# FFN: sample tokens as the stationary operand in the Strassen pairs, first down operands prepared during the pairs, last two down groups in one round

## What was changed

1. `sample` takes the tokens as the stationary operand and both 128-column blocks of weights as one moving operand: 24 matmuls of 256 columns in place of 48 of 128. The result has tokens on the partitions, so after each up pair two transposes and a ScalarE copy turn it back before it is stored.
2. The order in a pair becomes P1, P6, P7, P2, sample, P5, P4, P3, the operands are made in a matching order, and one semaphore counts all low parts.
3. The hidden operands of down group 0 are loaded and split during pairs 8 to 11 and 19, in the part of the activation buffers that no product reads any more. Four buffer places serve the other groups, and down weights of group 8 get a third place.
4. Down groups 9 and 10 share a round: 12 matmuls go into a bank before it is added to x, so there are 10 rounds of 18 additions.

```diff
-    STEPS = {name: i + 1 for i, name in enumerate(("P1", "P6", "P2", "tail", "P7", "P5", "P4", "P3"))}
+    STEPS = {name: i + 1 for i, name in enumerate(("P1", "P6", "P7", "P2", "tail", "P5", "P4", "P3"))}
...
-    MAKING = ("T2", "B11", "B21", "B12", "T3", "T1", "T4", "B22")
+    MAKING = ("T2", "T3", "B11", "B21", "B12", "T1", "T4", "B22")
...
+    ROUNDS = [(n,) for n in range(G - 2)] + [(G - 2, G - 1)]
+    FIRST_ROWS = 4
+    FIRST_AT = 8
...
-        wd = (mem.w1h[:, :], mem.w0[:, 0, :])
-        self.dh, self.dl = ([m[:, part * n:(part + 1) * n].rearrange("p (f n) -> p f n", f=FG) for m in wd] for part in range(2))
+        wd = (mem.w1h[:, :], mem.w1l[:, :], mem.w0[:, 0, :])
+        sets = [m[:, :].rearrange("p (t f n) -> p t f n", t=2, f=FG) for m in wd]
+        self.down_set = [sets[2] if n == self.G - 3 else sets[n % 2] for n in range(self.G)]
+        self.both = w0[:, 0:KC * CB].rearrange("p (f h t k n) -> p f h t k n", f=FG, h=2, t=2, k=self.HALF)
+        n = FG * P
+        self.first_tail = [m[:, CB + i * n:CB + (i + 1) * n].rearrange("p (f n) -> p f n", f=FG) for m, i in ((mem.gain_r, 0), (mem.gain_r, 1), (mem.gain, 1))]
...
+    def low_made(self, q, x):
+        return self.ready, len(self.MAKING) * q + self.MAKING.index(x) + 1
...
+    def hidden_rows(self, n):
+
+        rows = slice((n + 1) % 4 * FG, ((n + 1) % 4 + 1) * FG)
         return self.mem.xth[:, rows, :], self.mem.xtl[:, rows, :], self.mem.hidden_in[:, rows, :]
+
+    def first_rows(self, i):
+
+        return [m[:, i, CB:SEQ] for m in (self.mem.xth, self.mem.xtl, self.mem.hidden_in)]
+
+    def hidden(self, n, part, f, t):
+
+        if n:
+            return self.hidden_rows(n)[part][:, f, t * P:(t + 1) * P]
+        if t == NP:
+            return self.first_tail[part][:, f, :]
+        row, at = divmod(t, self.HALF)
+        return self.first_rows(2 * f + row)[part][:, at * P:(at + 1) * P]
...
         def load_hidden(n):
-            if n == 0:
-                sp.wait_ge(self.first_stored, 16 * 3 * FG)
+            for sem in self.quad_stored.values():
+                sp.wait_ge(sem, 16 * n)
+            if n < 3:
+                sp.wait_ge(self.steps, self.step(last, "P4"))
             else:
-                for sem in self.quad_stored.values():
-                    sp.wait_ge(sem, 16 * n)
-            if n < 2:
-                sp.wait_ge(self.steps, self.step(last, "tail"))
-            elif n == self.G - 1:
-                sp.wait_ge(self.steps, self.step(last, "P3"))
-            else:
-                sp.wait_ge(self.down_ready, (n - 1) * self.NY)
-            to = self.hidden_operand(n)[2]
-            sp.dma_start(to, self.hidden_d[n * FG:(n + 1) * FG].rearrange("f p t -> p f t")).then_inc(self.hid_loaded[n % 2], 16)
+                sp.wait_ge(self.down_ready, max(n - 3, 1) * self.NY)
+            sp.dma_start(self.hidden_rows(n)[2], self.hidden_d[n * FG:(n + 1) * FG].rearrange("f p t -> p f t")).then_inc(self.hid_loaded[n % 4], 16)
+
+        def load_first_hidden():
+
+            sp.wait_ge(self.first_stored, 16 * 3 * FG)
+            sp.wait_ge(self.x_low, len(self.X_SUMS))
+            for f in range(FG):
+                sp.dma_start(self.mem.hidden_in[:, 2 * f:2 * f + 2, CB:SEQ], self.hidden_d[f, :, 0:SEQ].rearrange("p (a n) -> p a n", a=2)).then_inc(self.first_hidden, 16)
...
+            if n == 2:
+                load_first_hidden()
+        sp.wait_ge(*self.low_made(last, "T4"))
+        sp.dma_start(self.first_tail[2], self.hidden_d[0:FG, :, self.SAMPLE].rearrange("f p t -> p f t")).then_inc(self.first_tail_loaded, 16)
...
                 pool.wait_ge(self.steps, self.step(self.PAIRS - 1, ("P7", "P3")[n]))
-            else:
+            elif n == self.G - 1:
+                pool.wait_ge(self.down_ready, (n - 3) * self.NY)
+            elif n != self.G - 3:
                 pool.wait_ge(self.down_ready, (n - 1) * self.NY)
-            round_high(pool, self.g, self.dh[par], self.raw_down[par]).then_inc(self.split_high, 1)
+            high, low = (self.down_set[n][:, part] for part in range(2))
+            round_high(pool, self.g, high, self.raw_down[par]).then_inc(self.split_high, 1)
             highs += 1
             pool.wait_ge(self.split_high, highs)
-            pool.tensor_tensor(self.dl[par], self.raw_down[par], f32(self.dh[par]), ALU.subtract).then_inc(self.down_split, 1)
+            pool.tensor_tensor(low, self.raw_down[par], f32(high), ALU.subtract).then_inc(self.down_split, 1)
...
         def sample(q, bank):
-            for x in ("B11", "B21", "B12", "B22"):
-                pe.wait_ge(self.ready[x], q + 1)
+            pe.wait_ge(*self.low_made(q, "B22"))
+            to = bank[:, 0:FG * P].rearrange("p (f n) -> p f n", f=FG)
+            for k in range(KC):
+                h, l = (self.both[:, :, k // self.HALF, part, k % self.HALF, :] for part in range(2))
+                pe.matmul(to, xth[:, k, self.SAMPLE], h, start=(k == 0), stop=False)
+                pe.matmul(to, xth[:, k, self.SAMPLE], l, start=False, stop=False)
+                ins = pe.matmul(to, xtl[:, k, self.SAMPLE], h, start=False, stop=(k == KC - 1))
+            ins.then_inc(self.steps, 1)
+
+        def turn_sample(m, bank):
+
+            pe.wait_ge(self.tail_used[1], m + 1)
             for f in range(FG):
-                to = bank[:, f * P:(f + 1) * P]
-                for k in range(KC):
-                    x = self.PLAIN[0, f][k // self.HALF]
-                    h, l = self.hi[x][:, k % self.HALF], self.lo[x][:, k % self.HALF]
-                    pe.matmul(to, h, xth[:, k, self.SAMPLE], start=(k == 0), stop=False)
-                    pe.matmul(to, l, xth[:, k, self.SAMPLE], start=False, stop=False)
-                    ins = pe.matmul(to, h, xtl[:, k, self.SAMPLE], start=False, stop=(k == KC - 1))
-            ins.then_inc(self.steps, 1)
+                ins = pe.transpose(bank[:, (FG + f) * P:(FG + f + 1) * P], self.sg[:, f, self.SAMPLE], self.g.ident[:, :])
+            ins.then_inc(self.tail_turned, 1)
...
             product(q, p6, "S2", "T2")
+            if q == 0:
+                pe.wait_ge(self.prod_done, 3 * FG)
+            else:
+                pe.wait_ge(self.w_done, q)
+            product(q, p7, "S3", "T3")
             if q:
                 pe.wait_ge(self.c11_done, q)
             product(q, p2, "A12", "B21")
-            if q == 0:
-                pe.wait_ge(self.prod_done, 3 * FG)
-            else:
+            if q:
                 pe.wait_ge(self.tail_used[1 - part], (q + 1) // 2)
+            if q and part == 0:
+                pe.wait_ge(self.tail_copied, m)
             sample(q, tail)
-            if q:
-                pe.wait_ge(self.w_done, q)
-            product(q, p7, "S3", "T3")
             if q:
                 pe.wait_ge(self.v5_done, q)
             product(q, p5, "S1", "T1")
+            if part:
+                turn_sample(m, tail)
...
-        def down(n, then=None):
-            hh, hl, _ = self.hidden_operand(n)
-            dh, dl = self.dh[n % 2], self.dl[n % 2]
+        def down(r, groups, then):
             free = [(sem, self.PAIRS) for sem in (self.p1_copied, self.v_done, self.c11_done, self.v5_done, self.c21_done, self.c12_done)]
-            pe.wait_ge(self.down_split, n + 1)
-            pe.wait_ge(self.hid_low, FG * (n + 1))
+            pe.wait_ge(self.down_split, groups[-1] + 1)
+            pe.wait_ge(self.hid_low, self.lows_before(groups[-1] + 1))
             for t in range(NT):
-                ts = slice(t * P, (t + 1) * P)
                 for c in range(2):
-                    cs, u = slice(c * CB, (c + 1) * CB), n * self.NY + 2 * t + c
+                    cs, u = slice(c * CB, (c + 1) * CB), r * self.NY + 2 * t + c
                     ring = len(self.Y_BANKS)
                     if u < ring:
                         pe.wait_ge(*free[u])
                     else:
                         pe.wait_ge(self.added, u - ring + 1)
                     to = self.mem.bank[self.Y_BANKS[u % ring]]
-                    for f in range(FG):
-                        pe.matmul(to[:, :], hh[:, f, ts], dh[:, f, cs], start=(f == 0), stop=False)
-                        pe.matmul(to[:, :], hh[:, f, ts], dl[:, f, cs], start=False, stop=False)
-                        ins = pe.matmul(to[:, :], hl[:, f, ts], dh[:, f, cs], start=False, stop=(f == FG - 1))
+                    for n in groups:
+                        dh, dl = (self.down_set[n][:, part] for part in range(2))
+                        for f in range(FG):
+                            hh, hl = (self.hidden(n, part, f, t) for part in range(2))
+                            pe.matmul(to[:, :], hh, dh[:, f, cs], start=(n == groups[0] and f == 0), stop=False)
+                            pe.matmul(to[:, :], hh, dl[:, f, cs], start=False, stop=False)
+                            ins = pe.matmul(to[:, :], hl, dh[:, f, cs], start=False, stop=(n == groups[-1] and f == FG - 1))
```

(164 more changed lines are left out.)

1 line of the change is left out of this document (removed).

## What the kernel has to compute

```python
def swiglu(xn, w_gu, w_down):
    gate, up = jnp.split(xn @ w_gu, [D_FF], axis=-1)
    return (jax.nn.silu(gate) * up) @ w_down

def trunk(...):
    for layer in range(DEPTH):
        ...                                   # mixer of the layer
        x = x + y
        x = x + swiglu(rms_norm(x, g_ffn[layer]), w_gu[layer], w_down[layer])
```

## Baseline

| | |
|---|---|
| time, median of 3 runs | 3407.61 us (3400.71 to 3410.97) |
| profiled execution, its own time / its span | 3410.65 us / 3409.2 us |
| mean granted TensorE clock | 0.961 |

### Its profile

How to read it: one execution, slowest core, us unless ns; L and a number is a source line. 1 busy time by engine, 2 the same in 40 slices (tenths; PEclk the granted TensorE clock), 3 DMA queues, 4 the chain that set the end, 5 groups by cost and what they waited for, 6 DMA issues and landing times. The chain is left out here.

```text
span 3409.2 us, 43051 instructions
## 1 busy us (share of the span) xinstructions
PE 3150.3 (92%) x17154; PEld 2592.4 (76%) x17154; DVE 1443.0 (42%) x2151; ACT 818.8 (24%) x1516; POOL 1492.8 (44%) x1019
## 2 busy tenths in 40 slices
PE   7999956999999989989999789988599999998999
PEld 5778835898888878868788566655489888887887
DVE  3114438542333266565143165523346323324565
ACT  3113312322222210121121144433123222221000
POOL 4413326365656542342323146650333666664331
PEclk9999988999999999999999879989799999999999
DMA  4326344311121242222322143327432121213222
GB/s 137 98 72 172 106 141 159 107 57 64 61 77 62 70 159 79 99 63 78 97 69 89 53 119 82 76 67 292 172 136 72 60 72 63 78 56 144 100 85 96
DMA packets 222653, 335.71 MB, mean 98 GB/s; under 512 B 37444, under 2 KB 142760, under 8 KB 222456
## 3 DMA queue, kind: packets, MB, share of 16 engines
q1 hardware_dynamic: 187848, 266.11, 24.1%
q10 hardware_dynamic: 32688, 61.62, 5.0%
q0 software_dynamic: 1920, 5.24, 0.4%
HBM read 239.06 MB, written 85.87 MB: 95 GB/s over the span
## 5 line engine op out<-in xcount | busy, mean ns | idle before, releaser
L63 POOL TENSOR_TENSOR A_w1h<-A_raw_a,g_one 128x1024 fp32r<-128x1024 f32 (+1 forms) x34 | 78.8, 2317 | 247.0 <-PE A_bank L1192 121.6
L1381 DVE TENSOR_TENSOR g_x<-B_bank,g_x 128x512 f32<-128x512 f32 x198 | 136.7, 690 | 110.5 <-PE B_bank L1192 110.5
L2413 POOL TENSOR_TENSOR fprompt_acc<-fprompt_acc,fprompt_prob 128x512 f32<-128x512 f32 (+3 forms) x160 | 152.3, 952 | 61.0 <-ACT fprompt_prob L2599 45.0
L1381 DVE TENSOR_TENSOR g_x<-A_bank,g_x 128x512 f32<-128x512 f32 x198 | 135.8, 689 | 100.3 <-PE A_bank L1192 100.3
L650 PE MATMUL A_bank<-A_w,A_xth 128*128 128x512 f32 x360 | 142.6, 396 | 0.2 <-DVE A_wide L757 0.2
L650 PE MATMUL A_bank<-A_w1h,A_xth 128*128 128x512 f32 x360 | 141.2, 392 | 0.0
L652 PE MATMUL A_bank<-A_w,A_xtl 128*128 128x512 f32 x360 | 141.1, 392 | 0.0
L651 PE MATMUL A_bank<-A_w,A_xth 128*128 128x512 f32 x360 | 141.0, 392 | 0.0
L652 PE MATMUL A_bank<-A_w1h,A_xtl 128*128 128x512 f32 x360 | 140.2, 389 | 0.0
L651 PE MATMUL A_bank<-A_w1l,A_xth 128*128 128x512 f32 x360 | 140.1, 389 | 0.0
L2599 ACT ACTIVATE fprompt_prob<-fprompt_scores 128x512 f32<-128x512 f32 (+1 forms) x192 | 88.6, 490 | 151.4 <-PE fprompt_scores L2506 80.4
(11 more groups left out here) (653 smaller groups left out, 9713.4 us busy)
## 6 DMA issues: line engine op xcount, KB each, us to landing
frun_v<-in_cache_v_dram SPq DMA_DIRECT2D x8, 2048.0 KB, 8.9
A_hidden_in<-hidden SPq DMA_DIRECT2D x10, 1152.0 KB, 5.2
B_hidden_in<-hidden SPq DMA_DIRECT2D x10, 1152.0 KB, 5.3
A_raw_b<-in_w_gu_dram SPq DMA_DIRECT2D x11, 1024.0 KB, 5.2
B_raw_b<-in_w_gu_dram SPq DMA_DIRECT2D x11, 1024.0 KB, 5.1
A_raw_a<-in_w_gu_dram SPq DMA_DIRECT2D x10, 1024.0 KB, 5.5
hidden<-A_wide SPq DMA_DIRECT2D x40, 256.0 KB, 2.0
B_raw_a<-in_w_gu_dram SPq DMA_DIRECT2D x10, 1024.0 KB, 5.5
```

The lines of the kernel that those rows point to most:

```text
L63: return pool.tensor_tensor(out, in_, ones, ALU.mult)
L1381: dve.tensor_tensor(xs, self.mem.bank[self.Y_BANKS[u % len(self.Y_BANKS)]][:, :], xs, ALU.add).then_inc(self.added, 1)
L2413: pool.tensor_tensor(to, to, new, ALU.add).then_inc(summed, 1)
```

## Forecast, written ahead of the run

TensorE was taken to bound the time. The sum was 3407.6 - 100 (`sample`) - 18 (wait ahead of down) - 11 (last round) + 5 (turns) + 6 (new waits) = 3290 us, range 3265 to 3320.

## Measured

Change in run time: -3.6%.

The changed kernel takes 3285.01 us (median; 3281.84 to 3290.47) against 3409.29 us (3400.71 to 3412.36) of the kernel before run beside it: 124.3 us less, a ratio of 0.9641 with a 95% interval of 0.9618 to 0.9664. The profiled execution has a span of 3280.3 us.

What follows compares the result with a forecast made beforehand.

Steps and rivals of the forecast that it cites:

- `sample` with half as many matmuls: In each of 40 pairs, `sample` falls from 5.31 to 2.8 us, taking off 2.5 us each, 100 us in all.
- the turns: After `sample`, turning the result back adds 40 transposes of 128 columns at about 0.11 us: 5 us more.
- 11.4 us of waiting ahead of down: Between pairs and down in each FFN, TensorE's wait for first hidden operands falls to about 2.5 us: 18 us gained.
- A last round with twice the matmuls per tile: In FFN 0's last group, it covers most of the 13.4 us transposes wait for VectorE's tiles: about 11 us gained.
- Fewer additions: On VectorE, fewer additions as such gain nothing, because VectorE is off the path.
- new waits in the pairs: In the shorter pairs, `sample` waits for all operands and the turn for VectorE: 6 us put against the gains.
- GpSimd's chain: Rounding and splitting between ScalarE and GpSimd falls behind, stalling TensorE 4 us in each of 40 pairs: near 3,440 us.

## Review

### Why the prediction was right, and which term was not

The forecast was 3290 us in a range of 3265 to 3320, faster with a chance of 0.94; 3285.01 us was measured. Its sum was right to 5 us, its terms were not all.

1. *TensorE bounds the pairs, and `sample` with half as many matmuls gives back 2.5 us in each of 40 pairs, about 100 us, less 5 us for the turns.* Right, and the main cause of the outcome: with the old `sample` put back alone the kernel took 3379.81 us, so `sample` is worth 94.8 of the 124.3 us. It went from 5.31 to 2.87 us (2.8 was forecast). Matmuls that each bring their own weights start 0.11 us apart at 128 columns, 0.12 at 256 and 0.23 at 512: from 128 to 256 columns the moving operand is almost free, and 24 matmuls replace 48. (The forecast's 24 x 0.12 is 2.88 rather than 2.8, which makes its 100 us 97.) The turns and the new order came out with the pairs' total: 444.0 us per FFN instead of 492.8, 97.6 us for both, against 95 forecast.

   The Trainium skill's page "TensorE: Matmul & The Clock Gate", section "LDWEIGHTS (loading the stationary operand)", gives a weight load as its columns divided by 1.2 in ns, an estimate of 107 ns for 128 columns. The spacing of 0.11 us at 128 columns agrees with that as a floor. The trace records each weight load at 0.19 us (median 192 ns), overlapping the next, and no run here took the weight load away, so it is not shown that the load sets the spacing.

2. *With the first down operands ready early, 11.4 us of waiting ahead of down shrink to about 2.5 us in each FFN, 18 us in all.* Wrong: this is the step that failed. The wait shrank to 9.2 us, and the step from the last pair to down gave 2.2 us per FFN, 4.4 in all. The forecast read the wait as one for late operands. It was mostly VectorE standing still: its operations with two SBUF inputs did not get on while GpSimd split the down weights of the second group, 3.60 + 4.83 us that start right when the last product ends. The change left one such operation on the path, the low part of the sample tokens' tail, which took 4.61 us for 128x256 elements. With that split moved behind the first output tile and nothing else altered, the operation took 0.42 us, the wait 2.2 us, about the forecast's 2.5, and the kernel 3272.36 us. The same move in the kernel before, without any early operands, cut its wait from 11.4 to 3.8 us and its time from 3406.89 to 3392.33 us. Behind both moves the kernels wait 2.2 and 3.8 us. That difference of 1.6 us per FFN cannot be put down to the early operands: in the kernel before, with the move, one VectorE product right ahead of the operands' split still took 2.96 us where it otherwise takes 0.69, beside GpSimd's split of the first group's down weights, which the new order of the products brings forward in the changed kernel. No run had the early operands alone, and none shows that they are worth anything.

   The Trainium skill's page "SBUF — State Buffer", section "Who interferes with whom", says that a VectorE instruction with two SBUF inputs contends with a GpSimd instruction that reads SBUF, that such contention is for an exclusive lock, and that issue order decides who blocks. By that rule the tail, which started 0.50 us behind GpSimd's second operation, should end right behind it; the trace agrees, with an end 0.28 us behind it. With the split moved, an addition that has its other input in PSUM took its 0.69 us, unaltered, inside GpSimd's operation.

3. *A last round with twice the matmuls per tile covers most of the 13.4 us that transposes wait for VectorE: 11 us.* The mechanism was right, the size was low: FFN 0's down went from 294.1 to 277.3 us, 16.8 us. The kernel before waited 13.9 + 1.8 us at these transposes, of which the forecast counted 13.4; the changed kernel does not wait there, and the granted clock of the end of FFN 0 rose from 0.92 (1450 to 1512 us) to 1.00 (1387 to 1450 us after). With each of the last two groups in a round of its own the kernel took 3305.29 us, 20.3 more, of which 16.6 us lie in FFN 0's down and 1.5 in the projection behind it, and the waits were back at 14.0 + 1.7 us.

4. *Fewer additions gain nothing.* Right: FFN 1, which has the joint round but no next tiles, went from 270.5 to 271.5 us in down, with a new wait of 0.9 us, and back to 270.5 with the joint round undone.

5. *About 6 us for new waits in the pairs; at worst GpSimd's chain stalls them.* Neither came: TensorE was busy for 240.00 of 240 us in the pairs with GpSimd at 172.96. (The 15.5 us of work per pair that the forecast gives the chain of ScalarE and GpSimd are about GpSimd's alone, 151.87 of 240 us at 24.6 us a pair; ScalarE's 67.17 of 240 us are not in them.)

So the term for the wait ahead of down was 13.6 us too high, and FFN 1's down lost 1.0 us; 5.8 us too little for the joint round, 6 us of reserve that was not needed and 2.6 us of the pairs made up for it. In the FFNs the gain was 117.8 us where the sum had 118: that the errors cancelled so closely was luck. The other 6.5 of the 124.3 us lie between the FFNs, where the forecast had no term. A right sum does not show that its terms are right.

### What to carry to other kernels

Where few tokens meet many weight columns, make the tokens the stationary operand: here the count of matmuls set the time up to 256 columns, and each cost 0.11 to 0.12 us. Before making operands earlier because TensorE waits for them, look at how long the last operation ahead of the wait takes beside its usual length: here it took ten times as long because it was held up, and moving the work of the other engine, an edit of a few lines, was worth 12.6 to 14.6 us. Price each wait by what ends it, not by what seems to come late.

### What the runs showed of the hardware

VectorE's operations with two inputs in SBUF were held up by GpSimd for whole operations, not slowed by a share: 4.61 us against 0.42 us for the same 128x256 elements, 3.46 against 0.69 us for 128x512, and each ended 0.28 to 0.55 us behind a GpSimd operation. GpSimd was held up as well: in the kernel before, its split of the second group's down weights took 4.05 and 5.49 us beside VectorE's low parts, 3.60 and 4.63 us when moved away from them.

A wait of TensorE can cost more than its length. After the 9.2 us the first nine matmuls of down ran at half clock (1.2 GHz) in FFN 0. With GpSimd's split of the second group's down weights moved behind the first output tile, they ran at full clock (2.4 GHz) after 2.2 us in FFN 0, yet in FFN 1 of that same kernel, after 2.3 us, the first eight ran at half clock; so did the first thirteen after 3.8 us in FFN 0 of the kernel before with the same move. The shorter wait alone did not keep the clock up. Granted clock in the third column from the end, matmuls in the first brackets; FFN 0 of the changed kernel:

```profile
1165.30:1169.20 3.90, 3.90 (x9) 3.11 (x10) 0.69 (x1) 1.97 (x3) 0.00 (x0) 0.50 1.03 418
```

With the split moved, FFN 0 and FFN 1:

```profile
1161.00:1164.90 3.90, 3.89 (x17) 3.27 (x18) 1.38 (x2) 0.00 (x0) 2.14 (x1) 1.00 1.06 417
2992.60:2996.00 3.40, 3.36 (x8) 2.71 (x9) 0.53 (x1) 0.00 (x0) 0.42 (x1) 0.52 1.05 417
```

The kernel before with the split moved, FFN 0:

```profile
1209.00:1214.30 5.30, 5.26 (x13) 4.13 (x14) 1.92 (x3) 0.00 (x0) 2.22 (x1) 0.50 1.03 411
```

In 3.90 us, 9 matmuls started in the first row and 17 in the second.
